# Issuing the modulation-weight loads from ScalarE's queue instead of SyncE's

### What is the reference?

```python
# first block
u = jnp.einsum("bsd,df->bsf", h, w_up[i])                       # d_ff = 2816
f_gate = causal_dwconv(u[..., :D_FF], conv_f_w[i]) + conv_f_b[i]
f = jax.nn.gelu(f_gate, approximate=True) * u[..., D_FF:]
x = x + jnp.einsum("bsf,fd->bsd", f, w_down[i])
# second block
mod = jax.nn.silu(c) @ w_mod[l] + b_mod[l]                      # w_mod: 1024 x 3072
mod_c = jax.nn.silu(c_ctx) @ w_mod[l] + b_mod[l]
```

### What was edited?

The loads of the 48 rows are taken from SP's program and put into ACT's. ACT issues rows 0 to 3 after the last gelu. The rest is issued in larger batches: a batch up to the rows of job 3 of part c-1, plus two, stands ahead of the high parts of part c, and one batch more stands behind the high parts of part 1. The waits on `mod_mac` go with the loads.

```diff
@@ sync_program
-        def mod_rows(rs):
-            for r in rs:
-                if r == 0:
-                    sp.wait_ge(sem("st_read"), 10 * PAIRS + 10)
-                    sp.wait_ge(sem("f_ready"), NF)
-                if r >= 4:
-                    sp.wait_ge(sem("mod_mac"), 2 * r - 5)
-                sp.dma_start(mod_row_buffer(r), A["w_mod_2"][0][...]).then_inc(sem(f"modw_in{r % 4}"), 16)
-        mod_rows(range(0, 4))
-        issued = [4]
-        def rows_until(j):
-            to = mod_rows_at(j // 8, j % 8).stop + 1
-            mod_rows(range(issued[0], min(48, to)))
-            issued[0] = max(issued[0], to)
         down_slab(0, 3)
         f_load(2)
         for n in range(4, 4 * (NDC - 1) + 2):
             down_slab(n // 4, n % 4)
-            rows_until(2 * n - 3)
             if n in (7, 11, 19):
...
@@ scalar_program
         f_hi(0, (2, 3))
         gelu(NF - 1)
+        def mod_rows(rs):
+            for r in rs:
+                if r == 0:
+                    act.wait_ge(sem("st_read"), 10 * PAIRS + 10)
+                    act.wait_ge(sem("f_ready"), NF)
+                if r >= 4:
+                    act.wait_ge(sem("mod_mac"), 2 * r - 5)
+                act.dma_start(mod_row_buffer(r), A["w_mod_2"][0][...]).then_inc(sem(f"modw_in{r % 4}"), 16)
+        mod_rows(range(0, 4))
+        issued = [4]
+        def rows_until(c, m):
+            to = min(48, mod_rows_at(c, m).stop + 2)
+            mod_rows(range(issued[0], to))
+            issued[0] = max(issued[0], to)
         for c in range(NDC):
             if 1 <= c:
+                rows_until(c - 1, 3)
                 f_hi(c, range(f_tiles(c)))
...
             if c == 1:
+                rows_until(0, 7)
                 for t in range(2):
```

More of the change, by code:

```diff
@@ L424, in sync_program @@
         f_store(T[1], NF - 1)
-        def mod_rows(rs):
-            for r in rs:
-                if r == 0:
-                    sp.wait_ge(sem("st_read"), 10 * PAIRS + 10)
-                    sp.wait_ge(sem("f_ready"), NF)
-                if r >= 4:
-                    sp.wait_ge(sem("mod_mac"), 2 * r - 5)
-                sp.dma_start(mod_row_buffer(r), A["w_mod_2"][0][(r % 8) * P:(r % 8 + 1) * P, (r // 8) * H:(r // 8 + 1) * H]
-                             ).then_inc(sem(f"modw_in{r % 4}"), 16)
-        mod_rows(range(0, 4))
-        issued = [4]
-        def rows_until(j):
-            to = mod_rows_at(j // 8, j % 8).stop + 1
-            mod_rows(range(issued[0], min(48, to)))
-            issued[0] = max(issued[0], to)
         down_slab(0, 3)
@@ L1464, in scalar_program @@
         gelu(NF - 1)
+        def mod_rows(rs):
[5 more added lines that the diff above has]
+                    act.wait_ge(sem("mod_mac"), 2 * r - 5)
+                act.dma_start(mod_row_buffer(r), A["w_mod_2"][0][(r % 8) * P:(r % 8 + 1) * P, (r // 8) * H:(r // 8 + 1) * H]
+                              ).then_inc(sem(f"modw_in{r % 4}"), 16)
+        mod_rows(range(0, 4))
[4 more added lines that the diff above has]
+            issued[0] = max(issued[0], to)
         for c in range(NDC):
             if 1 <= c:
+                rows_until(c - 1, 3)
                 f_hi(c, range(f_tiles(c)))
```

### Where does the old version spend its time?

How to read it: one execution, slowest core, us unless ns; L and a number is a source line. 1 busy time by engine, 2 the same in 40 slices (tenths; PEclk the granted TensorE clock), 3 DMA queues, 4 the chain that set the end, 5 groups by cost and what they waited for, 6 DMA issues and landing times.

```text
span 2066.4 us, 25341 instructions
## 1 busy us (share of the span) xinstructions
PE 1996.8 (97%) x9557; PEld 1657.5 (80%) x9557; DVE 1306.0 (63%) x1288; ACT 572.1 (28%) x747; POOL 858.0 (42%) x576
## 2 busy tenths in 40 slices
PE   6999999999999999999989999999999989999998
PEld 5888878888787788888877887878787878888887
DVE  4999996311648889889868885444524745556521
ACT  4000001301324333333331000343221245555511
POOL 2444455445335655655657654423033412112221
PEclk9999999999999999999999999999999999999999
DMA  4111111141112222212263432111131310000033
GB/s 137 53 49 51 41 46 46 50 122 54 51 41 62 78 75 91 91 63 90 92 244 119 154 122 95 52 41 32 31 123 52 85 32 1 11 11 1 1 133 92
DMA packets 188878, 145.29 MB, mean 70 GB/s; under 512 B 10035, under 2 KB 171776, under 8 KB 188800
## 3 DMA queue, kind: packets, MB, share of 16 engines
q1 hardware_dynamic: 187520, 141.84, 22.0%
q10 hardware_dynamic: 1280, 2.35, 0.4%
HBM read 124.25 MB, written 19.92 MB: 70 GB/s over the span
## 4 chain that ended last, share of the span: by engine, by line
PE 81%; DVE 8%; issue 4%; ACT 3%; POOL 3%; DMA 2%; SPq 0%; POOLq 0%; ACTq 0%; DVEq 0%
PE ps L629 50%; PE ps L848 18%; PE ps L1078 2%; POOL wlo L541 1%; DVE prob L2238 1%; PE ps L1092 1%; PE ps L1095 1%; PE ps L1089 1%; PE ps L1111 1%; PE ps L1086 1%; PE ps L1113 1%; PE ps L1112 1%; PE ps L1098 1%; PE ps L901 1%; DVE win_a L2195 1%
## 5 line engine op out<-in xcount | busy, mean ns | idle before, releaser
L538 POOL TENSOR_TENSOR small<-ones 128x1 f32<-128x1 f32 x126 | 46.3, 367 | 775.0 <-PE ps L629 712.2
L541 POOL TENSOR_TENSOR wlo<-raw,whi 128x1024 fp32r<-128x1024 f32 (+1 forms) x122 | 338.8, 2777 | 10.2
L629 PE MATMUL ps<-xa_hi,whi 128*128 128x512 f32 x992 | 314.6, 396 | 9.6 <-DVE xa_lo L2050 4.6
L629 PE MATMUL ps<-xa_lo,whi 128*128 128x512 f32 x992 | 309.6, 391 | 0.0
L629 PE MATMUL ps<-xa_hi,wlo 128*128 128x512 f32 x992 | 308.9, 390 | 0.0
L629 PE MATMUL ps<-xb_hi,whi 128*128 128x512 f32 x768 | 241.0, 395 | 11.5 <-POOL wlo L541 4.9
L629 PE MATMUL ps<-xb_lo,whi 128*128 128x512 f32 x768 | 238.2, 391 | 0.0
L629 PE MATMUL ps<-xb_hi,wlo 128*128 128x512 f32 x768 | 238.1, 391 | 0.0
L629 PEld LDWEIGHTS ps<-xa_hi,whi 128*128 128x128 f32 x992 | 184.2, 189 | 52.1 <-DVE xa_lo L2050 5.1
L629 PEld LDWEIGHTS ps<-xa_hi,wlo 128*128 128x128 f32 x992 | 186.8, 188 | 39.6
L629 PEld LDWEIGHTS ps<-xa_lo,whi 128*128 128x128 f32 x992 | 186.9, 188 | 39.3
(11 more groups left out here) (373 smaller groups left out, 3463.1 us busy)
## 6 DMA issues: line engine op xcount, KB each, us to landing
raw<-in_w_in SPq DMA_DIRECT2D x52, 512.0 KB, 3.9
t<-in_w_mod SPq DMA_DIRECT2D x48, 256.0 KB, 2.8
f_scratch<-t SPq DMA_DIRECT2D x22, 512.0 KB, 2.7
raw<-in_w_down SPq DMA_DIRECT2D x22, 512.0 KB, 4.1
raw<-in_w_up SPq DMA_DIRECT2D x40, 256.0 KB, 3.8
w_raw<-in_w_up SPq DMA_DIRECT2D x40, 256.0 KB, 3.6
f_raw_a<-f_scratch SPq DMA_DIRECT2D x5, 1024.0 KB, 5.5
x_columns<-in_x SPq DMA_DIRECT2D x8, 512.0 KB, 4.9
```

The source lines that it names most:

```text
L538: nc.gpsimd.tensor_tensor(small[:, 106 + slab.slot:107 + slab.slot], ones[:, 0:1], ones[:, 0:1], ALU.mult)
L541: nc.gpsimd.tensor_tensor(lo, src, f32(hi), ALU.subtract).then_inc(split_done, 1)
L629: ins = mm(dst[j], w, r[j], start=first and f, stop=last and l)
```

### How long did it take before?

| | |
|---|---|
| median of 3 runs | 2068.46 us (2067.37 to 2069.68) |
| the profiled execution's own time | 2068.46 us |
| its span in the trace | 2066.4 us |
| PE busy | 1996.8 us, 97% of the span |
| DVE busy | 1306.0 us, 63% |
| POOL busy | 858.0 us, 42% |
| ACT busy | 572.1 us, 28% |
| loads of `w_mod` | 48 of 256 KB, 2.8 us each from issue to landing |
| macs of L1772 | 84, 108.1 us, mean 1334 ns |

### What was expected?

PE was taken to bound the kernel, busy 1996.8 of 2066.4 us, so any new wait is paid in full. Waits 33.8 + slow clock 7.5 - part 4 gain 7.4 = +33.9 on 2068.46: 2102.4 us, range 2089 to 2117.

### What happened to the run time?

New time over old: 1.0157, so slower.

The changed kernel takes 2101.03 us (median of 4 runs, 2100.0 to 2101.7), the kernel before 2068.36 us over the same comparison: 1.0157 times as long, 95% interval 1.0140 to 1.0175. The profiled execution of it took 2099.9 us, its span is 2097.4 us.

The account below looks back on a forecast made before the run.

Parts of the forecast that it names:

- ACT's queue holds the high parts, POOL's order takes that to PE: Parts 1 to 3: ACT waits for macs, delaying high parts, POOL's low parts and slab 4c+2's split; PE waits 33.8 us.
- The macs before the gate run at 0.7 us each: DVE's macs before ACT's waits in parts 1 to 3: 0.7 us each, as POOL's low parts come behind them.
- The first rival: Gating macs in parts 1 to 3 keep today's pace; waits together 45.2 us, sum +45.3, 2113.8 us; chance 0.10.
- 16.6 us from the macs to PE's restart: Parts 1 to 3: last row's issue, first high part, four low parts, slab 4c+2's split and handovers together take 16.6 us.
- Waits of 8.0, 13.7 and 12.1: PE's waits in us for slab 4c+2 in parts 1, 2 and 3; sum 33.8 us.
- The slow clock costs 2.5 us a wait, 7.5 in all: After each of the three waits PE restarts at 1.2 GHz, full clock back 5 us later; 7.5 us lost.
- a choice between two bounds: Slow clock after the three waits: bounds 0 and 17.1 us, the latter in proportion to the wait; 7.5 taken.
- Part 4 gains 7.4 us: Part 5's tiles go out 5.1 us earlier on SP, removing PE's 4.93 us wait and 2.5 us of slow clock.
- What I set against it, a queue held by a wait: SP before part 5's tiles: queue held by a wait, not an issue; so little given to rival of failed part 4 gain, 0.07.
- Rows 0 to 3 cost nothing: Ahead of the context's squares: their loads take 1.3 us of ACT, at most 2.6, covered by 3.36 us idle DVE time.
- the range: Forecast range for the whole kernel, 2089 to 2117 us; takes in rivals of 2113.8, 2112.0 and 2109.8, leaves out 2061.1.

Follow-up runs that it names:

- the first experiment: Against the changed kernel, ACT's high parts of parts 2, 3 and 4 go ahead of their batch of row loads; 2060.63 us, 0.9958 of before.
- the fifth: Against the changed kernel, POOL makes the low parts of parts 2, 3 and 4 behind the split of slab 4c+2; 2063.65 us, 0.9977 of before.
- the fourth experiment: Against the changed kernel, the batch ahead of the high parts of parts 2, 3 and 4 runs to job 4's rows plus two; 2121.10 us, 1.0246 of before.
- the second experiment: Against the kernel before, with all row loads on SP, part 5's f tiles load ahead of rows 46 and 47; 2059.89 us, 0.9953 of before.

### Why was the prediction right, and where it was not?

The forecast was 2102.4 us and +33.9; measured are 2101.0 and +32.7. By its own steps:

- **ACT's queue holds the high parts, POOL's order takes that to PE**: right. The chain above names each link, the first experiment takes the cause away, the fifth cuts the link on POOL.
- **The macs before the gate run at 0.7 us each**: right. Four in 2.73 us, expected 2.8; with the low parts moved away they fell from 6.66 us, and rose to it again when the first experiment put the low parts back. The Trainium skill (SBUF — State Buffer, Who interferes with whom) says that a DVE instruction with two SBUF inputs and a GpSimd instruction that reads SBUF lock each other out. The traces agree that both sides lose, and show that DVE loses more: a mac takes 1.67 us in place of 0.68, a low part 2.58 (10.33 / 4) in place of 2.31 (9.25 / 4, with DVE idle). The first rival needed today's pace here and is ruled out.
- **16.6 us from the macs to PE's restart**: 16.56, 15.87 and 16.45, from DVE's ends 1128.75, 1189.38 and 1250.06. Waits of 8.0, 13.7 and 12.1 were forecast and 7.75, 13.02 and 11.80 measured. That the sum came so close is in part luck, since two of its terms were off in opposite ways: the four low parts took 10.32, 9.64 and 10.22 us where 10.8 was taken, and each split took 4.5 (in part 1 from 1140.6 to 1145.2) where 4.2 was.
- **The slow clock costs 2.5 us a wait, 7.5 in all**: 6.5. That it does not grow with the wait was a choice between two bounds, and the fourth experiment bears it out at 17 us. The forecast that the low clock comes after the wait missed half of the picture: it is already low while PE waits, as the stretches below show.
- **Part 4 gains 7.4 us**: 7.5, and the second experiment shows that it comes from the order on SP. The rule of the Trainium skill (DMA: Bandwidth & Descriptors, Issuing engines are not separate DMA queues), that another issuing engine saves only issue time, fits what was found: the second queue gave nothing (2060.6 us at best order) that a swap on the first did not give (2059.9). What I set against it, a queue held by a wait, is a matter of order and not of the number of queues.
- **Rows 0 to 3 cost nothing**: wrong, by some 0.5 us. I counted only the issue, 1.3 us and at most 2.6, against 3.36 us of idle DVE time. Measured are 2.47 us for the four, and, left out altogether, the wait ahead of them: the loads wait for the last f tile, so ACT began them at 1064.33, where it had begun the squares at 1062.76. The squares started 4.1 us later, at 1066.90.

The sum came out 1.2 us too high in the waits and 1.0 us in the clock, and 0.5 us too low at the start of the stage. The stage as a whole cost 32.0 us where 33.9 was forecast; these misses are small against the range. That the medians differ by 32.7, nearer to the forecast, is not to its credit: the traces differ by 31.0, and what the clock did behind the stage (last section) was no part of the sum.

### What carries over to other kernels?

Before a load is moved to another engine's queue, read what it waits for, not how long its issue takes: on an engine that works in program order, a wait for a free buffer holds back everything behind it, and the price is the whole chain behind that point up to the bounding engine (here 16 us), less the slack. Put what the bounding engine needs next ahead of such a wait, on whichever queue: one load moved ahead of two others on SP gave the entire gain. And where an edit changes nothing in the time, look for two effects that cancel, as in the kernel with the shorter batch.

### What was not expected of the hardware?

**The clock falls within a wait of PE, and not in the shortest.** Engines by stretch in the changed kernel (length; busy time of PE, PEld, DVE, ACT, POOL; PE's granted clock; DMA share; GB/s), around the wait from 1192.2 to 1205.25:

```profile
1195.00:1200.00 5.00, 0.00 (x0) 0.00 (x0) 5.00 (x3) 0.00 (x0) 5.00 (x3) 0.60 0.08 17
1200.00:1205.00 5.00, 0.00 (x0) 0.00 (x0) 1.78 (x2) 0.00 (x0) 4.92 (x4) 0.50 0.28 88
1205.00:1210.00 5.00, 4.75 (x12) 3.78 (x13) 0.00 (x0) 0.00 (x0) 3.67 (x4) 0.54 0.33 105
1210.00:1215.00 5.00, 5.00 (x32) 4.44 (x31) 1.96 (x3) 0.00 (x0) 0.00 (x0) 1.00 0.32 105
```

The time below 2.4 GHz that PE works through is what costs, and it came to 1.6 to 2.6 us in each of seven waits of 4.9 to 17 us. In the kernel with the shorter batch the waits of 1.04 and 1.11 us left the clock at 1.00, that of 2.97 us did not:

```profile
1135.00:1140.00 5.00, 3.96 (x18) 2.95 (x17) 5.00 (x5) 0.00 (x0) 4.16 (x4) 1.00 0.47 150
1185.00:1190.00 5.00, 4.08 (x11) 3.25 (x12) 5.00 (x5) 0.00 (x0) 4.15 (x4) 0.66 0.50 157
```

**The clock also dipped where PE did not wait.** In the kernel before, first fence, PE is busy for all of 1535 to 1545 us, and the clock reads 0.72 and 0.94. In the changed kernel, second fence, the same work shows 1.00.

```profile
1535.00:1540.00 5.00, 5.00 (x22) 4.22 (x22) 5.00 (x5) 0.00 (x0) 0.00 (x0) 0.72 1.02 406
1540.00:1545.00 5.00, 5.00 (x22) 4.03 (x21) 0.60 (x1) 0.14 (x1) 0.00 (x0) 0.94 1.01 323
```
```profile
1566.00:1571.00 5.00, 5.00 (x33) 4.24 (x32) 5.00 (x6) 0.00 (x0) 0.00 (x0) 1.00 1.01 405
1571.00:1576.00 5.00, 5.00 (x24) 4.14 (x23) 2.21 (x2) 0.00 (x0) 0.00 (x0) 1.00 1.03 387
```

Time lost by it: 5 x 0.28 + 5 x 0.06 = 1.7 us, which is of the size of the 1.2 us that the spans give back: from DVE's first add of part 5 to the end it is 2066.4 - 1305.84 = 760.6 us before and 2097.4 - 1338.07 = 759.3 in the changed kernel. The kernels with the shorter and with the longer batch have the dip at this place too, the other four of the experiments do not. In the kernels with the high parts first and with the tiles first that last stretch is again 759.2 and 759.3 us, so some 1.3 us of their lead over before, trace against trace, are this dip and not their edit.

What PE did just ahead of the dip is in the rows. It made 20 products of one column each (first row, before). The changed kernel has the same 20 there and no dip behind them (second row):

```profile
1533.79 2.39 PE L976 MATMUL ps<-ones,sq_kr 64*128 64x1 f32 x20
```
```profile
1566.40 2.39 PE L954 MATMUL ps<-ones,sq_kr 64*128 64x1 f32 x20
```

A longer fall stands in all eight traces behind 32 such products, which end 3.5 us after 1454.44 in the kernel before: the four stretches of 5 us from 1455 on read 0.87, 0.79, 0.55 and 0.77 with PE busy for all of them (the products that follow the 32 are up to 256 columns wide where most of the kernel's are 512). Whether such products set the dip off stays open, since no kernel here changed them.

**The four loads of rows 0 to 3, issued in a row, take ACT 2.47 us**, 0.38 to 0.95 us each, where a single one takes 0.33. It is not ACT's doing alone: SP took 2.40 us for the same four before, and behind the squares ACT took 1.82. What makes the difference was not tried.
